# The last stage of a one-layer decoder kernel: experts' rows added to h by accumulating transfers, and the branch gain folded into the gate weights

**Trace summary.** The page is one execution under the profiler, slowest core; times in us unless marked ns, Lnnn a source line. Parts: engine busy times, 40 slices in busy tenths (PEclk is TensorE's granted clock), DMA queues, the critical chain, the costliest instruction groups (busy, mean ns, idle before and its releaser), DMA issues.

```text
span 1494.2 us, 36367 instructions
## 1 busy us (share of the span) xinstructions
PE 1463.3 (98%) x15688; PEld 816.3 (55%) x15688; DVE 733.3 (49%) x1643; ACT 246.4 (16%) x449; POOL 99.4 (7%) x130
## 2 busy tenths in 40 slices
PE   9999999999999999999999999999999999999987
PEld 8999999987543334333344333344333344333575
DVE  5468333354655444543354543354543454545685
ACT  5433322224100000000000000000000000001236
POOL 0000000000000001000001000001000001000050
PEclk9999999999999999999999999999999999999999
DMA  8421922356999999999999999999999999999861
GB/s 285 146 63 52 324 87 86 110 190 246 342 375 405 413 414 413 404 410 416 415 414 415 405 407 415 414 415 412 401 410 411 413 412 411 399 408 411 342 215 47
DMA packets 57305, 492.14 MB, mean 329 GB/s; under 512 B 11079, under 2 KB 16439, under 8 KB 27300
## 3 DMA queue, kind: packets, MB, share of 16 engines
q1 hardware_dynamic: 50212, 473.59, 79.7%
q0 software_dynamic: 6928, 17.49, 3.3%
q10 hardware_dynamic: 96, 0.07, 0.0%
HBM read 478.28 MB, written 29.53 MB: 340 GB/s over the span
## 4 chain that ended last, share of the span: by engine, by line
PE 89%; DVE 4%; DMA 3%; ACT 2%; issue 1%; SPq 0%; DVEq 0%; ACTq 0%
PE ps L2494 41%; PE ps L2504 21%; PE ps L2088 11%; PE ps L2279 3%; DMA raw_pair<-w_up_pairs 3%; PE ps L2028 2%; PE ps L2030 2%; PE ps L2029 2%; PE ps L2491 2%; PE ps L2473 1%; ACT S L900 1%; DVE hq L1906 1%; DVE S L1316 1%; PE ps L2310 0%; PE ps L2659 0%
## 5 line engine op out<-in xcount | busy, mean ns | idle before, releaser
L2494 PE MATMUL ps<-raw_pair,xT 128*32 128x512 f32 x5688 | 620.6, 596 | 0.0
L2494 PEld LDWEIGHTS ps<-raw_pair,xT 128*32 128x32 f32 x5688 | 182.6, 111 | 422.3 <-issue 422.3
L2504 PE MATMUL ps<-raw_pair,acT 128*32 128x256 f32 x5760 | 316.3, 379 | 0.0
L2504 PEld LDWEIGHTS ps<-raw_pair,acT 128*32 128x32 f32 x5760 | 187.1, 110 | 135.9 <-issue 17.4
L1790 DVE TENSOR_SCALAR gl<-ps 128x256 f32<-128x256 f32 x94 | 34.2, 419 | 438.0 <-ACT gl L1094 438.0
L1832 DVE STREAM_TRANSPOSE acT<-arow 32x192 f32<-32x192 f32 (+1 forms) x512 | 187.1, 366 | 7.4
L1822 DVE STREAM_TRANSPOSE xT<-xg 32x256 f32<-32x256 f32 x372 | 161.8, 435 | 11.5 <-DMA xg<-m_rows,ius 5.8
L1094 ACT ACTIVATE gl<-ps 128x256 f32<-128x256 f32 x94 | 29.4, 384 | 651.2 <-PE ps L2494 623.9
L2088 PE MATMUL ps<-aTh,wh 128*128 128x272 f32 x512 | 107.3, 291 | 0.1
L2088 PE MATMUL ps<-aTh,wl 128*128 128x272 f32 x512 | 106.0, 289 | 0.0
L2088 PE MATMUL ps<-aTl,wh 128*128 128x272 f32 x512 | 105.7, 288 | 0.0
(11 more groups left out here) (436 smaller groups left out, 1215.0 us busy)
## 6 DMA issues: line engine op xcount, KB each, us to landing
raw_pair<-w_up_pairs SPq DMA_DIRECT2D x122, 2048.0 KB, 16.0
raw_pair<-w_down_pairs SPq DMA_DIRECT2D x60, 2048.0 KB, 17.1
raw_pair<-w_mix SPq DMA_DIRECT2D x25, 1024.0 KB, 5.2
raw_pair<-w_up_pairs SPq DMA_DIRECT2D x9, 1024.0 KB, 5.4
y_rows<-c_zero SPq DMA_DIRECT2D x4, 2176.0 KB, 21.6
raw_pair<-w_down_pairs SPq DMA_DIRECT2D x8, 1024.0 KB, 19.0
yk<-y_rows SPq DMA_DIRECT2D x8, 1024.0 KB, 8.4
raw_pair<-w_ple_chunks SPq DMA_DIRECT2D x4, 1024.0 KB, 21.9
```

The costliest lines, as they stand in the source:

```text
L2494: ins = mmul(ps[32 * j:32 * j + 32, b, :], xT[:, k, 32 * g:32 * g + 32], w[:, 512 * q:512 * q + 512], start=False, stop=(k == UPC - 1))
L2504: ins = mmul(ps[32 * j:32 * j + 32, bank + b, 0:LB], a, raw[slot][:, D * (k % 2) + LB * q:D * (k % 2) + LB * q + LB], start=(k == 0), stop ...
```

**Starting point.**

| | us |
|---|---|
| median of 3 runs | 1496.6 |
| lowest, highest | 1496.05, 1497.66 |
| the profiled execution's own time | 1496.07 |
| its span in the trace | 1494.2 |
| TensorE busy in it | 1463.3 (98%) |
| VectorE, ACT, Pool busy | 733.3, 246.4, 99.4 |

**Computes.**

```
hp = hp + y_all[:n_prompt]          # y_all: sum over 4 experts of gate * expert(x)
hs = hs + y_all[n_prompt:]

def _ple(h, p, g, w_gate, w_proj):
    gate = jax.nn.sigmoid((_rmsnorm(h, g) @ w_gate).astype(jnp.float32))
    return h + (gate * (p @ w_proj).astype(jnp.float32)).astype(h.dtype)

_rmsnorm(x, g) = x * rsqrt(mean(x*x) + 1e-5) * g
output: _rmsnorm(h, g_final)
```

**Change tried.** It has these parts.

1. The planes of tiles 1 to 3 are no longer loaded to `yk` and summed by Pool and VectorE. Pool issues, for each plane, a transfer that adds the plane to `hq[i]` where it lies in SBUF. The four transfers into one `hq[i]` are chained: each waits on Pool for the landing of the one before. Tiles 1 and 2 take turns; tile 3 follows.
2. The branch gain is no longer multiplied into `xnb`. It is now a column per partition (`gpc`, 128 x 8), applied to the gate weights when these are split: by ACT as the scale of its copy, and by VectorE as the scalar. Each 128x2048 instruction becomes four of 128x512. TensorE transposes `hq[i]` itself.
3. The gate chunks are laid out in another order: chunk g now holds rows of half g // 2 and columns of half g % 2, so tile 0's first two chunks need only its first half.
4. Tile 0's additions go by halves, and TensorE turns its second half inside the gates. Tile 1's transposes stand after all four chunks of tile 0, behind tile 2's bias and last rows.
5. SP loads the fourth gate chunk after tile 0's and 1's rows, no longer waits between tiles, and no longer loads the gain rows. The rounding and splitting of chunks 2 and 3 come later on ACT and VectorE. Tile 4's four planes are added by VectorE one by one.

```diff
+            sp.dma_start(gpc[:], A["g_ple_cols"]).then_inc(gf_in, 16)
...
-            sp.dma_start(gple[:], A["g_ple_rows"]).then_inc(gf_in, 16)
...
                 sp.dma_start(hq[i][:], h_dram[rows]).then_inc(x_in[i], 16)
-                sp.dma_start(yk[i % 2][:, 0:2, :], y_parts[rows, 0:2, :]).then_inc(x_in[i], 16)
-                sp.dma_start(yk[i % 2][:, 2:4, :], y_parts[rows, 2:4, :]).then_inc(x_in[i] if i else y_in, 16)
+                if i == 0:
+                    sp.dma_start(yk[0][:, 0:2, :], y_parts[rows, 0:2, :]).then_inc(x_in[0], 16)
+                    sp.dma_start(yk[0][:, 2:4, :], y_parts[rows, 2:4, :]).then_inc(y_in, 16)
             sp.wait_ge(scattered, 16 * nb - 16)
             tile_rows(0)
-            sp.wait_ge(tiles_done, TB + 12 * nb)
             tile_rows(1)
+            sp.wait_ge(tiles_done, TB + 12 * nb - 7)
+            sp.dma_start(gate_r[3][:], A["w_ple_chunks"][4]).then_inc(landed[8], 16)
+            tile_rows(2)
+            tile_rows(3)
...
-            pool.wait_ge(scattered, 16 * nb - 16)
-            for i in range(1, NT):
-                y = yk[i % 2] if i < NT - 1 else yk4
-                pool.wait_ge(x_in[i], 64 if i < NT - 1 else 144)
-                for k in (0, 2):
-                    nc.gpsimd.tensor_tensor(y[:, k, :], y[:, k, :], y[:, k + 1, :], ALU.add).then_inc(pair_sum, 1)
+            def plane(i, k):
+                if k:
+                    pool.wait_ge(planes_in[i - 1], 16 * k)
+                else:
+                    pool.wait_ge(x_in[i], 32)
+                nc.gpsimd.dma_start(hq[i][:], y_parts[P * i:P * i + P, k, :], accum_op=ALU.add).then_inc(planes_in[i - 1], 16)
+            for k in range(TOPK):
+                plane(1, k)
+                plane(2, k)
+            for k in range(TOPK):
+                plane(3, k)
...
-                nc.scalar.activation(gate_h[g - 1][:], gate_r[g - 1][:], ACT.Copy).then_inc(rounded, 1)
+                act.wait_ge(gf_in, 16)
+                for j in range(KH):
+                    cols, k = slice(512 * j, 512 * j + 512), KH * ((g - 1) // 2) + j
+                    ins = nc.scalar.activation(gate_h[g - 1][:, cols], gate_r[g - 1][:, cols], ACT.Copy, scale=gpc[:, k:k + 1])
+                ins.then_inc(rounded, 1)
...
-            round_ple(3)
             act.wait_ge(tiles_done, TB + 12 * nb)
...
-            round_ple(4)
+            round_ple(3)
...
             n_high(0)
+            round_ple(4)
...
             split_ple(2)
-            split_ple(3)
...
-            add_rows(0)
+            add_half(0, (0, 1))
+            add_half(1, (0, 1))
+            add_half(0, (2, 3))
+            h_half_of(0)
...
+                if i < NT - 1:
+                    dve.wait_ge(planes_in[i - 1], 16 * TOPK)
+                else:
+                    dve.wait_ge(y_add, 12)
                 dve.wait_ge(bd_mm, i + 2)
                 nc.vector.tensor_tensor(hq[i][:], slot2(BIAS_SLOT[i])[:, 0:w], hq[i][:], ALU.add).then_inc(h_add, 1)
-                nc.vector.tensor_tensor(xnb[:, i % 3, 0:w], hq[i][:], gain, ALU.mult).then_inc(nrow, 1)
...
-            h_rows(0)
-            n_low(0)
+            add_half(1, (2, 3))
+            n_low_half(0)
+            h_half_of(1)
+            split_ple(3)
+            n_low_half(1)
             split_ple(4)
...
-                for g in range(4):
+                for at_g, g in enumerate((0, 2, 1, 3) if i else range(4)):
...
+                    if i == 0 and g == 0:
+                        n_turn_half(1)
-                    if g == (1 if i else 2) and i + 1 < NT:
+                    if at_g == (1 if i else 3) and i + 1 < NT:
+                        if i == 0:
+                            bias_rows(2)
+                            last_rows(2)
                         n_turn(i + 1)
```

128 lines of the change are left out of this document (57 added, 71 removed).

**Effect.** The kernel now needs 0.83% more time.

| | before | after |
|---|---|---|
| median us (4 runs each, same chip) | 1496.75 | 1508.19 |
| lowest, highest | 1496.05, 1497.66 | 1507.23, 1513.68 |
| time of the profiled execution | 1496.07 | 1513.68 |
| its span | 1494.2 | 1511.8 |

The changed kernel is slower by 11.4 us: ratio 1.0083, interval 1.0066 to 1.0099. Run again beside the experiments it came to 1510.83 us, ratio 1.0091 [1.0069, 1.0114]. The profiled execution is the longest of its four, 5.5 us above the median, so two profiles can't be subtracted from each other at their ends. I count instead from one mark that all kernels share: the start of the last experts' down matmuls on TensorE, a row `PE ... ps<-raw_pair,acT ... x192`. It lies at 1397.43 before and at 1399.32 after; 1.9 us of the difference was there already. From the mark to the end it is 96.8 us before and 112.5 after.

The account below looks back on a forecast made before the run. TensorE was taken as the bound, the end moving with tile 1's gates. Those gates 5.97 us later, minus 0.32 for tile 3, gave 1496.07 + 5.65 = 1501.7, plus 0.5 against the median: 1502 us, range 1494 to 1513.

Parts of the forecast that it names:

- Part 1: Before the last matmuls: with the third split moved, `yn` starts 1.4 us earlier; the 3.28 us hole shrinks to about 1.9.
- Part 2: Tile 0's first half: its gates start between 1420.6 and 1422.1, taken as 1421.1, against 1423.47 before.
- Part 3: Tile 0's gates to tile 1's: gates at 1438.3; 2.3 us gained with tile 3's 0.32, bounds 3.6 and 1.0.
- rows in time: Condition on the stretch to tile 1's gates: tile 1's rows are complete, so TensorE does not wait for them.
- Part 4: Tile 1's chained accumulating transfers: fourth landing at 1441.4, gates at 1446.25, 5.97 us later; +5.65 us after tile 3's 0.32.
- The term for a quiet queue: Landing time of tile 1's second to fourth planes, without SP's loads beside them: 5.5 us each.
- is empty near 1424: SP's queue holds about 3 MB after `hq1` and runs out near 1424, so only the first plane runs beside it.
- Part 5: Tile 3's chain: transposes can start at 1462.7, TensorE arrives at 1465; in time by 2 us, no cost.
- in time: Rival at tile 1's transposes: planes take 3.7 us, nothing waits; 1493.8 or 1494.3 us, range 1493 to 1496; chance 0.3.
- Both chains late: Rival: over 6.3 us a plane, tile 3's waits set the end; at 7.2 us, 1511 to 1512; chance 0.18.
- In each other's way: Rival: each tile 2 plane adds 1 to 2 us to tile 1's next; +4.5, 1506.5 us; chance 0.07.

Follow-up runs that it names:

- e1: Changed kernel with planes of tiles 1 to 3 loaded by SP and summed by Pool and VectorE as before; 1495.50 us, ratio 0.9992.
- e3: Changed kernel with the twelve accumulating transfers in the order tile 1, tile 2, tile 3; 1523.14 us, ratio 1.0174.
- the second profile: Changed kernel, unchanged, run and profiled again beside the experiments; median 1510.83 us, ratio 1.0091, 110.0 us from the mark.
- e5: Changed kernel with 34 extra matmuls on TensorE, results thrown away, in the idle time before tile 1's transposes; 1506.70 us, ratio 1.0071.
- e4: Changed kernel with the same twelve transfers written plainly to a spare buffer, so planes are left out of h; 1503.29 us, ratio 1.0043.

**Why the prediction was right, and where it was off.**

The forecast was slower, 1502 with a range of 1494 to 1513; it came out slower, at 1508.2. The loss is 11.4 us where 5.65 were forecast, so the size was about half. The mechanism was the one named: TensorE idle ahead of tile 1's transposes, for VectorE's `h`, for a transfer into `hq`. Point by point, times after with the 1.9 us of the mark taken off:

- *Part 1.* `yn` at 1408.06 (forecast 1408.8), right behind the down matmuls; the wait for `yl` is 1.10 us (forecast 1.9). The four split instructions took 2.74 us (about 3).
- *Part 2.* Tile 0's gates at 1420.8, forecast 1421.1. The fillers didn't decide: they ran at the full clock (3.43 us for 14, before 5.07), and the half of tile 0's `h` was last.
- *Part 3.* e1 tests it: turn 1 at 40.2 us from the mark. Planned were gates 1 at 1438.3, which is 40.9 from the mark; e1 had 43.7. The 2.8 us are mainly VectorE's split beside Pool's sums (1.81), and 1.23 of waiting for `hq`, which this part had excluded by "rows in time". That these parts alone gain 2.3 us isn't seen, and isn't excluded: e1's interval reaches from 3 us less to 0.6 more. (The bounds given there, 3.6 and 1.0, stand without their sum; part 2's spread alone gives 2.8 and 1.3.)
- *Part 4*, the step that was off by the most. `hq1` landed at 1417.4, exactly as foreseen. The chain after it was planned as 7.2 + 3 x 5.5 and took 9.3, 8.4, 5.4, 5.4: with the waits between them 29.4 us to `h` instead of 24.0, or 5.4 us more. The term for a quiet queue was right (5.5 against 5.4). What failed is "is empty near 1424": SP's queue ran until about 1434 on the trace after, with 0.8 MB behind 1424. The planes themselves hold it up, for from 1424 to 1436 they took 79.5% of the engines. Two planes, not one, ran beside it, the first at 9.3 us instead of 7.2 and the second at 8.4 instead of 5.5. At this place the second was slow only with tile 2's planes in flight as well: e3 has 5.9 for it.
- *Not in the sum.* The clock: after a hole of 10.8 us it stayed at 1.2 GHz through the transposes and 5 us of gates. That is 0.8 us on the way to tile 1's gates and 2.4 until tile 3's transposes. It was left out because in the profile before the hole of 3.33 us had left it at 1.00. But the same profile shows 0.50 behind the wait of 3.28 us for `yl`, and the hole that was forecast was some 6 us, so there was a row to price it by.
- *Part 5.* Tile 3 waited 0.74 us. Forecast was 2 us to spare. TensorE came 8.65 us later than planned (5.4 by tile 1's planes, 0.8 and 2.45 by the clock). Tile 3's chain was later still by 3 us, and so ate its reserve. The step that this part had wrong is one landing time for all: tile 3's first plane, issued with two others in flight, took 9.5 us (9.0 in the second profile, in e5 too), and its last 6.7. In the second profile, whose last plane took 5.7 us, the chain was in time.

By terms: 5.65 forecast, + 5.4 planes, + 0.8 and 2.45 clock, + 0.74 tile 3, + 0.67 behind it: 15.7 us against the profile that it started from. The median difference is smaller, 11.4 and 14.0 us, because the typical execution of the kernel before is longer than that profile. The profiled execution, at 1513.68 us, lies just outside the range; that the median lies well inside it is partly luck, since the terms left out fell on a starting profile that was itself a short one.

Of the rivals, *in time* fell by the landing times (nowhere under 5.2). *Both chains late* (over 6.3 us a plane) was half right: the median of twelve is 6.2 (5.7 in the second profile), but by two slow pairs at the start and tile 3's first plane, and not by a steady pace. *In each other's way* was half right too: two planes issued some 3 us apart in a quiet stretch do not slow each other (5.4 to 5.6, alone 5.6 to 5.8), but beside SP's loads tile 1's second plane took 1.2 to 2.5 us more than in e3, and three in flight gave 9.5. The Trainium skill's rule for transfers that Pool issues ("DMA: Bandwidth & Descriptors", section "Anatomy of one DMA — SWDGE (gpsimd) path") gave 3.2 us. For plain writes e4 comes near it in a quiet stretch, 3.7 to 4.0; for accumulating ones it is 2.2 us short, beside other traffic 5 and more.

What stays open: how the loss divides between the clock and the chain in a typical execution, since e5 moved both; why the clock falls in one idle stretch and not in another of the same length; why tile 3's first plane takes 8 to 9.5 us in each run with this order of planes, which no experiment took apart; and whether tile 4's small loads, moved behind the chain, would give the first planes their 5.5 us. That wasn't tried. No version beat the kernel before; e1 is level with it.

**What to carry to other kernels.**

A chain of dependent transfers costs the landing time of each link, one after another; four of 5.5 us are only free where the result is wanted some 23 us after the first can start, and links that run beside other traffic cost more. Additions that a transfer makes are taken off VectorE and Pool, but they are paid on the DMA engines at about double the price of a plain load, so look first at whether these are the resource in demand. And when an idle stretch of TensorE grows past what the trace has shown to be harmless, count the lower clock after it as well.
